# Second mixer: attention in pairs of key/value heads of one query block, retention on two PSUM banks

## What was changed

- An attention unit is now both key/value heads of one query block: 16 units instead of 32. The scores of both heads go to banks 2 and 3, their transposes together to bank 7, and each step of the softmax on VectorE handles both heads in one instruction; the exponential stays one instruction per head.
- A unit starts in every second step. Scores of unit `g` and transposes of unit `g - 1` share a step; the mix of `g - 1` comes in the step between. In the mix the two heads alternate.
- `sc`, `pr` and the transposed probabilities hold one unit (both heads) where they held two of one head.
- The retention uses banks 5 and 6 only. Its variances are copied to SBUF per head, and the final root is two instructions. The spread of the first norm is copied from bank 7 to SBUF before VectorE scales with it.

```diff
-FIRST_UNIT, TURN_LAG, MIX_LAG = 3, 2, 3
+FIRST_UNIT = 3
...
-        sc, pr = sb("sc", [P, 2, 1 + 2 * P]), sb("pr", [P, 2, 1 + 2 * P])
+        sc, pr = (sb(nm, [P, KV_HEADS, 1 + 2 * P]) for nm in ("sc", "pr"))
...
-        SCORE, TURN, ATT_OUT = B[:, 2, :], B[:, 3, :], B[:, 4, :]
-        variance = B[:, 2, 2 * P:2 * P + R_HEADS * NB]
+        SCORE, TURN, ATT_OUT = B[:, 2:4, :], B[:, 7, :], B[:, 4, :]
+        variance = B[:, 6, 0:NB]
...
                 def scores(g):
...
-                    nc.tensor.matmul(SCORE[:, 0:width(b)], q[r, t, block(b)], key[r, max(b - 1, 0) * P:(b + 1) * P],
-                                     start=True, stop=True).then_inc(scored, 1)
+                    for kv in range(KV_HEADS):
+                        r = slice(kv * A_HD, kv * A_HD + A_HD)
+                        last = nc.tensor.matmul(SCORE[:, kv, 0:width(b)], q[r, t, block(b)], key[r, max(b - 1, 0) * P:(b + 1) * P],
+                                                start=True, stop=True)
+                    last.then_inc(scored, 1)
...
                 def turn(g):
...
-                    for j in range(width(b) // P):
-                        last = nc.tensor.transpose(TURN[:, block(j)], pr[:, g % 2, 1 + j * P:1 + (j + 1) * P], ident)
+                    for kv in range(KV_HEADS):
+                        for j in range(n):
+                            last = nc.tensor.transpose(TURN[:, block(kv * n + j)], pr[:, kv, 1 + j * P:1 + (j + 1) * P], ident)
...
                 def mix(g):
...
                     for j in range(n):
-                        last = nc.tensor.matmul(ATT_OUT[kv * A_HD:kv * A_HD + A_HD, block(b)],
-                                                value[:, b - n + 1 + j, kv * A_HD:kv * A_HD + A_HD],
-                                                pt[:, g % 2, block(j)], start=(j == 0), stop=(j == n - 1))
+                        for kv in range(KV_HEADS):
+                            last = nc.tensor.matmul(ATT_OUT[kv * A_HD:kv * A_HD + A_HD, block(b)],
+                                                    value[:, b - n + 1 + j, kv * A_HD:kv * A_HD + A_HD],
+                                                    pt[:, block(kv * n + j)], start=(j == 0), stop=(j == n - 1))
...
                 def ret_rotate(t):
...
                     if t:
                         pe.wait_ge(centred, t)
+                        pe.wait_ge(var_out, t)
...
                 for s in range(MIX_STEPS):
-                    g = s - FIRST_UNIT
+                    g, between = divmod(s - FIRST_UNIT, 2)
...
-                    if 0 <= g < ALL:
+                    if not between and 0 <= g < ALL:
                         scores(g)
-                    if 0 <= g - TURN_LAG < ALL:
-                        turn(g - TURN_LAG)
-                    if 0 <= g - MIX_LAG < ALL:
-                        mix(g - MIX_LAG)
+                    if not between and 0 <= g - 1 < ALL:
+                        turn(g - 1)
+                    if between and 0 <= g - 1 < ALL:
+                        mix(g - 1)
...
+                def variance_out(t):
+                    act.wait_ge(var_done, t + 1)
+                    nc.scalar.activation(r_var[:, t * NB:(t + 1) * NB], variance, ACT.Copy).then_inc(var_out, 1)
...
                 ret_square(R_HEADS - 1)
                 silu(3)
+                act.wait_ge(var_out, R_HEADS - 1)
+                n = (R_HEADS - 1) * NB
+                nc.scalar.activation(r_std[:, 0:n], r_var[:, 0:n], ACT.Sqrt, bias=eps[:, 0:1], scale=1.0 / P).then_inc(r_root, 1)
                 act.wait_ge(var_done, R_HEADS)
-                nc.scalar.activation(r_std[:], variance, ACT.Sqrt, bias=eps[:, 0:1], scale=1.0 / P).then_inc(r_root, 1)
+                nc.scalar.activation(r_std[:, n:n + NB], variance, ACT.Sqrt, bias=eps[:, 0:1], scale=1.0 / P).then_inc(r_root, 1)
...
                 def probabilities(g):
...
-                    nc.vector.tensor_scalar(pr[:, g % 2, 0:n], pr[:, g % 2, 0:n], rinv[:, u:u + 1], None, ALU.mult
-                                            ).then_inc(normed, 1)
+                    nc.vector.tensor_tensor(pr[:, :, 1:n], pr[:, :, 1:n], rinv[:, b, :].unsqueeze(2).to_broadcast([P, KV_HEADS, n - 1]),
+                                            ALU.mult).then_inc(normed, 1)
```

More of the change, by code:

```diff
@@ L2639, in second_mixer_phase @@
     FIRST_WEIGHTS = {2: 0, 4: 1}
[L2640 to L2643, removed]
+    ALL = R_HEADS * NB
+    assert R_HEADS == A_HEADS // KV_HEADS and FIRST_UNIT + 2 * ALL + 2 <= MIX_STEPS
     first_step = [2 * (m - AHEAD) for m in range(WEIGHTS)]
@@ L2666, in second_mixer_phase @@
     w_in = k.sems(name, " ".join(f"w_in{r}" for r in range(RING)))
-    (scored, masked, max_done, exp_done, inv, normed, turned, turned_out, o_done, o_out, sunk) = k.sems(
-        name, "scored masked max_done exp_done inv normed turned turned_out o_done o_out sunk")
+    (scored, masked, max_done, exp_done, inv, normed, turned, turned_out, o_done, o_out) = k.sems(
+        name, "scored masked max_done exp_done inv normed turned turned_out o_done o_out")
     (rotated, cosd, sind, pair_done, outer, inner_done, att_ready, kz_turned, kz_copied, kv_done, state, ro_done, ro_out,
-     mean_done, centred, r_squared, var_done, r_root, r_inv, r_normed, final, r_spread) = k.sems(
+     mean_done, centred, r_squared, var_done, var_out, r_root, r_inv, r_normed, final, r_spread) = k.sems(
         name, "rotated cosd sind pair_done outer inner_done att_ready kz_turned kz_copied kv_done state ro_done ro_out "
-              "mean_done centred r_squared var_done r_root r_inv r_normed final r_spread")
+              "mean_done centred r_squared var_done var_out r_root r_inv r_normed final r_spread")
     q, rq, rkey, gate, rout = qkg, qkg[:, 4:8, :], qkg[:, 8:12, :], qkg[:, 12:16, :], out[:, 4:8, :]
@@ L2697, in second_mixer_phase @@
         std, by_token = sb("std", [P, 2, NB]), sb("by_token", [P, 2, NB])
-        sc, pr = sb("sc", [P, 2, 1 + 2 * P]), sb("pr", [P, 2, 1 + 2 * P])
-        nmax, mass, rinv = sb("nmax", [P, N]), sb("mass", [P, N]), sb("rinv", [P, N])
+        sc, pr = (sb(nm, [P, KV_HEADS, 1 + 2 * P]) for nm in ("sc", "pr"))
+        nmax, mass, rinv = (sb(nm, [P, NB, KV_HEADS]) for nm in ("nmax", "mass", "rinv"))
+        r_var = sb("r_var", [P, R_HEADS * NB])
         r_std, r_token = sb("r_std", [P, R_HEADS * NB]), sb("r_token", [P, R_HEADS * NB])
-        pt = out[:, 3, :].rearrange("p (r n) -> p r n", r=2)
+        pt = out[:, 3, :]
         qx, kz, S, r_both = out[:, 4, :], out[:, 5, :], out[:, 6, :].rearrange("p (b n) -> p b n", b=NB), out[:, 7, :]
@@ L2791, in scores @@
                 def scores(g):
-                    t, (kv, b) = g // N, UNITS[g % N]
-                    r = slice(kv * A_HD, kv * A_HD + A_HD)
-                    if g % N == 0:
+                    t, b = divmod(g, NB)
+                    if b == 0:
                         pe.wait_ge(evicted, by_vector(MIX_ORDER.index(("q", t))))
                     if g:
-                        pe.wait_ge(masked, g)
+                        pe.wait_ge(masked, 2 * g)
                     else:
                         pe.wait_ge(summed, 3)
-                    nc.tensor.matmul(SCORE[:, 0:width(b)], q[r, t, block(b)], key[r, max(b - 1, 0) * P:(b + 1) * P],
-                                     start=True, stop=True).then_inc(scored, 1)
+                    for kv in range(KV_HEADS):
[3 more added lines that the diff above has]
+                    last.then_inc(scored, 1)
                 def turn(g):
-                    _, b = UNITS[g % N]
+                    n = width(g % NB) // P
                     pe.wait_ge(normed, g + 1)
@@ L2807, in turn @@
                         pe.wait_ge(turned_out, g)
-                    for j in range(width(b) // P):
-                        last = nc.tensor.transpose(TURN[:, block(j)], pr[:, g % 2, 1 + j * P:1 + (j + 1) * P], ident)
+                    else:
+                        pe.wait_ge(spread_out, 2)
+                    for kv in range(KV_HEADS):
+                        for j in range(n):
+                            last = nc.tensor.transpose(TURN[:, block(kv * n + j)], pr[:, kv, 1 + j * P:1 + (j + 1) * P], ident)
                     last.then_inc(turned, 1)
                 def mix(g):
-                    t, (kv, b) = g // N, UNITS[g % N]
+                    t, b = divmod(g, NB)
                     pe.wait_ge(turned_out, g + 1)
@@ L2816, in mix @@
                         pe.wait_ge(values_out, NB)
-                    if t and g % N == 0:
+                    if t and b == 0:
                         pe.wait_ge(o_out, t)
@@ L2844, in ret_inner @@
                     for b in range(NB):
-                        last = nc.tensor.matmul(B[:, 7, block(b)], kp[:, block(b)], qp[:, block(b)], start=True, stop=True)
+                        last = nc.tensor.matmul(B[:, 5, block(b)], kp[:, block(b)], qp[:, block(b)], start=True, stop=True)
                     last.then_inc(inner_done, 1)
```

(115 more changed lines are left out.)

## What the kernel has to compute

```python
# attention, per block of 128 queries against two blocks of keys (one for block 0)
scores = jnp.einsum('bnqhgd,bnkhd->bnhgqk', qb, kk) * (HEAD_DIM ** -0.5)
scores = jnp.where(valid, scores, MASK_VALUE)
probs = softmax(concatenate([scores, sink]))[..., :-1]
out = jnp.einsum('bnhgqk,bnkhd->bnqhgd', probs, vv)
# retention, per head and chunk of 128
inner = jnp.einsum('bnqhd,bnkhd->bnhqk', qc, kc) * d_intra
o_inner = jnp.einsum('bnhqk,bnkhe->bnqhe', inner, vc)
kv_chunk = jnp.einsum('bnkhd,kh,bnkhe->bnhde', kc, zeta, vc)   # summed into a decaying state
o_cross = jnp.einsum('bnqhd,bnhde->bnqhe', qc, prev) * xi
o = o_inner + o_cross
o = (o - mean(o)) * rsqrt(var(o) + GN_EPS) * silu(gate)
```

## Baseline

| what | value |
|---|---|
| time, median of 3 runs | 2921.86 us (2921.46 to 2926.86) |
| the profiled execution's own time | 2931.68 us |
| its span in the profile | 2929.6 us |
| PE busy over the span | 2823.1 us (96%) |
| DVE busy over the span | 1924.3 us (66%) |
| ACT busy over the span | 1028.3 us (35%) |

### Profiler output for the unedited kernel

How to read it: one execution, slowest core, us unless ns; L and a number is a source line. 1 busy time by engine, 2 the same in 40 slices (tenths; PEclk the granted TensorE clock), 3 DMA queues, 4 the chain that set the end, 5 groups by cost and what they waited for, 6 DMA issues and landing times. The chain is left out here.

```text
span 2929.6 us, 42724 instructions
## 1 busy us (share of the span) xinstructions
PE 2823.1 (96%) x16022; PEld 2505.9 (86%) x16022; DVE 1924.3 (66%) x3282; ACT 1028.3 (35%) x1503; POOL 588.4 (20%) x420
## 2 busy tenths in 40 slices
PE   6999899999999999999998999999999999899998
PEld 6877578899787899999998999999998776688877
DVE  4576464443634479999966767878877655488843
ACT  3433153222433243444443333333334333322222
POOL 2332000000000057565653222222220000100000
PEclk9999899999999999999999999999999999999999
DMA  2111122201222248788899989999996111222232
GB/s 95 59 51 37 44 94 94 94 29 57 86 95 96 91 141 297 244 286 279 276 285 338 366 320 344 341 342 341 343 343 208 58 44 47 69 94 94 92 93 75
DMA packets 273030, 496.61 MB, mean 170 GB/s; under 512 B 121313, under 2 KB 178785, under 8 KB 272114
## 3 DMA queue, kind: packets, MB, share of 16 engines
q1 hardware_dynamic: 217586, 335.20, 35.2%
q0 software_dynamic: 36864, 134.23, 12.4%
q10 hardware_dynamic: 18432, 25.17, 2.3%
HBM read 442.10 MB, written 52.43 MB: 169 GB/s over the span
## 5 line engine op out<-in xcount | busy, mean ns | idle before, releaser
L285 PE MATMUL banks<-experts_third,weights_low 128*128 128x384 f32 x1024 | 348.2, 340 | 0.0
L283 PE MATMUL banks<-experts_third,weights_high 128*128 128x384 f32 x1024 | 345.2, 337 | 1.1 <-DVE experts_third L2196 1.1
L284 PE MATMUL banks<-experts_third,weights_high 128*128 128x384 f32 x1024 | 345.1, 337 | 0.0
L283 PE MATMUL banks<-hn_high,weights_high 128*128 128x264 f32 (+1 forms) x832 | 284.5, 342 | 6.7 <-PEq L515 2.4
L284 PE MATMUL banks<-hn_low,weights_high 128*128 128x264 f32 (+1 forms) x832 | 275.5, 331 | 0.0
L285 PE MATMUL banks<-hn_high,weights_low 128*128 128x264 f32 (+1 forms) x832 | 275.4, 331 | 0.0
L1969 ACT ACTIVATE weights_high<-weights_raw 128x1024 fp32r<-128x1024 f32 x128 | 135.8, 1061 | 345.5 <-PE banks L285 345.5
L2010 POOL TENSOR_TENSOR weights_low<-weights_raw,weights_high 128x1024 fp32r<-128x1024 f32 x63 | 151.4, 2403 | 489.6 <-ACT weights_high L1912 489.2
L283 PE MATMUL banks<-hb_high,weights_high 128*128 128x384 f32 x688 | 240.6, 350 | 9.1 <-DVE weights_low L2175 6.8
L284 PE MATMUL banks<-hb_low,weights_high 128*128 128x384 f32 x688 | 233.9, 340 | 0.0
L285 PE MATMUL banks<-hb_high,weights_low 128*128 128x384 f32 x688 | 233.9, 340 | 0.0
(11 more groups left out here) (565 smaller groups left out, 7016.2 us busy)
## 6 DMA issues: line engine op xcount, KB each, us to landing
weights_raw<-in_u SPq DMA_DIRECT2D x128, 512.0 KB, 3.5
weights_raw<-in_v SPq DMA_DIRECT2D x128, 512.0 KB
early_experts<-experts_A ACTq DMA_DIRECT2D x128, 192.0 KB
expert_weights<-shared SPq DMA_DIRECT2D x48, 512.0 KB
shared<-expert_weights SPq DMA_DIRECT2D x128, 192.0 KB
shared<-early_experts SPq DMA_DIRECT2D x128, 192.0 KB
weights_raw<-in_w_up SPq DMA_DIRECT2D x44, 512.0 KB, 3.4
weights_raw<-in_w_xbc SPq DMA_DIRECT2D x24, 512.0 KB, 3.5
```

The costliest lines, as they stand in the source:

```text
L283: nc.tensor.matmul(to, w[0], x[0], start=start, stop=False)
L284: nc.tensor.matmul(to, w[0], x[1], start=False, stop=False)
L285: return nc.tensor.matmul(to, w[1], x[0], start=False, stop=stop)
```

## Timing with the edit

The kernel now needs 0.74% less time.

The changed kernel took 2901.95 us (median of 4 runs, 2896.77 to 2905.85) against 2922.35 us before (median of 4 runs, 2921.46 to 2926.86): a ratio of 0.9926, 95% interval 0.9909 to 0.9943. It is 20.4 us faster where 11 us were forecast, and lies just under the range.

The account below looks back on a forecast made before the run. The prediction took TensorE to bound the second mixer. From 2921.9 us it took 8.5 us for boundaries and 3 us for overlap and added 0.3 us for the end, giving 2911 us, range 2902 to 2919.

Parts of the forecast that it names:

- TensorE sets the pace and only its queue counts: Second mixer: TensorE is busy 40.00 of 40 us, so only its queue's work or a new wait there moves the end.
- fewer boundaries save 8.5 us: Second mixer, attention groups in TensorE's queue: boundaries cost 0.71 instead of 1.24 us per pair, 8.5 us less over 16 pairs.
- the overlap of the halves brings 3 us: Attention scores and mix: adjacent matmuls in different array halves may overlap, up to 0.42 us each per pair; 3 us counted.
- the end of the mixer costs up to 0.3 us more: End of the second mixer: the final root becomes two instructions, at most 0.27 us more, entered as 0.3 us.
- a new wait of about 1 us per pair might turn the gain around: Bank 5 or single score buffer stalls TensorE in each pair or retention step, about 2928 us; chance of slower 0.08.

## Looking back

### Why the prediction was wrong in size and right in kind

The main cause of the measured 20.4 us is that the two heads' matmuls now stand together in TensorE's queue and run at the same time, scores in the two halves of the rows, mixes in the two halves of the columns. This is 11.8 of the 22.4 us that the mixer's stretch from the first scores to the last dense product became shorter (178.3 to 155.9 us). Putting both heads into one half, with everything else as changed, lengthened that stretch from 155.9 to 167.7 us. The kernel's own time moved the same way but less clearly: 0.9949 of the kernel before (2911.92 us beside 2927.55 us), against 0.9926 for the change (2901.95 us beside 2922.35 us), with intervals that overlap. The rest, 10.6 of 22.4 us, comes from fewer and larger groups in the queue.

**That TensorE sets the pace and only its queue counts** was right. It is busy for 40.00 of 40 us in the middle of the mixer before and after.

**That fewer boundaries save 8.5 us** was right in kind and somewhat small: the change without any overlap still took 10.6 us off the stretch (178.3 to 167.7 us). The forecast charged a boundary of 0.16 us behind every set of transposes and every mix, whatever stood next. The starts show that the neighbour sets this price. The last transpose of a set started 0.20 us ahead of a mix (half of the columns), but 0.11 us ahead of a retention group and 0.03 us ahead of a dense product, which both use the whole array. Before, all but one set stood in front of a mix; after, none does. So the transposes gave 4.1 us where the forecast had 16 x 0.16 = 2.6 us, and twelve retention groups that no longer stand behind a mix gave 0.1 us each, 1.2 us that the forecast did not have. Scores and mixes gave 0.25 us each less than forecast. Put another way, each group of scores or mix is one change from the whole array to a half and one back. The change halves their number from 128 to 64, and 10.6 us for 64 is about 0.17 us for each; that is an estimate from the two stretches.

**That the overlap of the halves brings 3 us** is the step that failed. Its full price was in the forecast, up to 0.42 us for the scores and as much for the mix of each pair, and that was measured: scores of 0.63 us grew to 1.06 us and a mix of 0.59 us to 1.01 us when both heads shared one half. With 12 pairs that see two blocks of keys at 0.84 us and 4 that see one at about half of that, this is 11.8 us. The forecast counted a quarter of it, on the ground that no row showed an overlap. The trace of before did have such a row, in the first block: seven fp32 matmuls of 64 rows and 256 columns, taken by turns from partitions 0 to 63 and 64 to 127. From its timeline:

```profile
605.08 1.99 PE L851 MATMUL banks<-gla_v,gla_kdt 64*128 64x256 f32 x14
607.00 0.48 PE L277 MATMUL banks<-consts 128*128 128x256 f32 x1
```

Fourteen records pass in 1.92 us. At 0.21 us for a record of 256 columns one after the other they would need 2.9 us. The column halves had their rows too, just ahead of it: sixteen fp32 matmuls that use 128 rows and 64 columns of the array, two in one half and then two in the other:

```profile
602.87 0.34 PE L840 MATMUL banks<-gla_qe,gla_kn 128*64 128x64 f32 x4
603.03 0.29 PE L840 MATMUL banks<-gla_qn,gla_ke 128*64 128x64 f32 x4
...
604.00 0.22 PE L842 MATMUL banks<-gla_qe,gla_kn 128*16 128x16 f32 x2
```

Their 32 records pass in 1.13 us. A mix record moves 128 columns of data and takes 0.11 us; these move 64. By half of its time they would need about 1.8 us one after the other; that is an estimate. Reading these rows would have put about 12 us on the step, and the sum at about 2902 us.

The Trainium skill states the rule on its page "TensorEngine Tiling (Array Packing)", under Key Properties: different tiles can execute their weight loads and matmuls in parallel. The runs agree for both kinds of half, and for fp32 matmuls: 0.63 against 1.06 us, and 0.59 against 1.01 us.

**That the end of the mixer costs up to 0.3 us more** was right for the term itself: the split of the final root costs 0.21 us. But the end as a whole became 1.9 us shorter in the profiled pair. The attention is over one step earlier, so ScalarE gets to the gates earlier and TensorE starts the last variances 0.23 us behind the last dense product instead of 1.69 us; most of that is spent again on waiting for the last gate and the table of the root, and the small matmuls that spread the root start 3.89 us behind the last dense product instead of 4.08 us. That is 0.2 of the 1.9 us. The rest goes with the clock: before, these 32 small matmuls had a granted clock of 0.50 (1.2 GHz) from 2466 to 2470 us and took 6.70 us; after, they had 1.00 (2.4 GHz) and took 3.84 us. That isn't a steady gain of the change. The kernel with only the scores in one half, its end as changed, had a clock of 0.57 there (window 2451 to 2455 us), and 11.9 us from the last dense product to the next phase; the kernel with both in one half had 10.8 us again.

**That a new wait of about 1 us per pair might turn the gain around** did not come. The softmax of a pair had two steps, and neither the single score buffer nor the shared banks of the retention stopped TensorE: its one wait in the stretch was 0.3 us, in a group of the norm.

### What to carry to other kernels

Where heads have 64 features, put the small matmuls of two heads side by side in TensorE's queue, with operands in different halves of the partitions (scores) or outputs in different halves (mix): here eight records took the time of four. Look for a row elsewhere in the same trace that shows the mechanism before giving it a small weight; a count of records over the distance to the next start is enough. And take the price of a boundary together with its neighbour: a group on the whole array was cheaper in front of other work on the whole array than in front of a group on half of it.

### What the runs showed of the hardware

- Two matmuls in different halves overlap though they don't stand next to each other in the queue: with four records of one half ahead of four of the other, the mix took 0.60 us against 0.59 us when they alternate, and two records were open from the first 0.05 us on, where one half alone had one. On its page "TensorE: Matmul & The Clock Gate", Part 3, the Trainium skill says that matmuls keep their order in start and end. For the start the 0.60 us show otherwise between column halves, and the measurement decides; the halves of the single records are inferred, as the trace does not name them.
- Entering a group that uses half of the rows or of the columns from dense products costs 0.09 us (0.32 us where the dense rhythm is 0.23 us), while transposes that follow dense products directly showed no such cost (2420.28 to 2420.52 us, 0.24 us, in the changed kernel). The first whole-array group behind a half one pays as well: a retention group of two records took 0.96 us behind a mix and 0.86 us behind transposes. The Trainium skill's page "TensorEngine Tiling (Array Packing)", Key Properties, says that changing the tiling mode drains TensorE; these distances agree with it, though no run here separates the drain from the rest.
- The identical first block took 6.5 us less in the profiled execution after than in the one before (its last small matmuls started at 327.8 and 334.3 us). In one stretch of it the windows read as follows, before and then after:

```profile
250.00:300.00 50.00, 46.25 (x359) 33.92 (x355) 34.43 (x54) 16.21 (x21) 10.33 (x6) 0.93 0.07 22
```

```profile
250.00:300.00 50.00, 46.01 (x401) 35.13 (x401) 36.93 (x58) 16.21 (x21) 10.35 (x6) 0.99 0.07 22
```

  The third column from the end is the clock, 0.93 and 0.99. The four executions of the changed kernel alone lie between 2896.77 and 2905.85 us. How much of such a spread is the clock is not shown. It lies outside the stretch that was read, which came out at 155.9 and 156.0 us in the two kernels with both halves in use.
